# Moving sixteen small weight blocks, holding background steps by one block, and splitting a preparation step in a two-block float32 kernel

## The chip, the cores and the metric

One Trainium2 chip, one of its NeuronCores. The metric is the device time of one execution in microseconds (us); smaller is better. The core's engines work side by side, each through its own list of instructions in the order in which they were written: TensorE (PE, matrix products), VectorE (DVE), ScalarE (ACT), GpSimd (POOL) and SyncE (SP, which issues nearly all the loads here). They wait for one another through semaphores alone, so an instruction whose wait is not yet met holds everything behind it on its engine.

## What is computed

Two transformer blocks run one behind the other on 1024 tokens of width 1024, in float32. The lines below are the mixer and feed-forward parts of the first block that matter here (cut).

```python
def conformer_conv_mixer(glu_in, b_glu, w_dw, b_dw, g_ln, b_ln, w_conv_out, b_conv_out):
    ...
    u = jax.nn.silu(layer_norm(u, g_ln, b_ln))
    return u @ w_conv_out + b_conv_out

def dilated_attention_mixer(q, k, v, rel_bias_table, w_attn_out):
    ...
    alpha = jax.nn.softmax(jnp.stack(lses, axis=0), axis=0)
    o = jnp.einsum('gbsh,gbshd->bshd', alpha, jnp.stack(outs, axis=0))
    o = o.reshape(B, S, ATTN_OUT_W).astype(w_attn_out.dtype)
    return o @ w_attn_out
```

In the first block the two mixers' outputs are gated, added ("merged") and multiplied by a matrix called mix_out here; a SwiGLU feed-forward follows. The second block's norms are modulated: 6 x 1024 shifts and gains come from a context vector times a large matrix ("mod" here), two context columns in all. Its mixer is a gated delta rule, run over the tokens in both directions: within a tile of 128 tokens, in chunks of 64, a unit-triangular system made of keys, betas and decays is inverted, and a state (key width x value width for each head) is carried from tile to tile. Pooling, an output matrix (w_out) and a second feed-forward follow.

## The kernel before

Every float32 product is made of three products of rounded parts (hi x hi, lo x hi, hi x lo), so a weight block is split once into whi (a copy on ACT, L2099) and wlo (a subtraction on DVE, L2330), and one product of 128 x 128 by 128 x 512 costs three PE instructions.

A Python class, `Plan`, writes one list of steps ahead of time, and each engine's program walks that list in order; nothing is scheduled while the chip runs. What stands where on an engine is thus set by the order in which the plan's functions call `add`. Beside the main loops there are **background streams**: Python generators that write one small group of steps at each `yield`. `pump(n)` advances n of them in turn, and `finish_background()` pumps until all are empty. A main loop that calls `pump` after a weight block thereby places some background work behind that block on every engine.

**Weights.** One list of blocks (from `first_plan`, `second_plan`, `ffn_plan`) says in which order weights are taken. SP fetches them ahead, 512 KB for a full block, into three raw buffers, up to four blocks beyond the one in use. Most blocks are split into hi and lo and free their raw buffer then; a "mod" block is used unsplit and keeps its raw buffer until its products are done. `modulate()` handles one mod block: eight products with the context (16 PE records, `bank<-context,raw`, two columns wide) and one DVE addition. If the next block of the list isn't a mod block it does nothing.

**First mixing** (`first_mix_outputs`). Two streams come first and are drained by `finish_background()`: `conv_norm` (layer norm over channels of the convolution's output, half of the tokens: a 2 MB load into the tile conv, means by matmul, squares, root, and then for each of eight chunks a product with rs on DVE, an activation into half_hi on ACT and a subtraction into half_lo on DVE) and `merge` (for each of four token tiles, load the attention groups' sums, weigh and add them into the tile o, and turn o by PE into oT). Then, for each half of the tokens, eight pairs of blocks conv_out and attn_out are multiplied, and after each pair `modulate()` is called: the plan's list holds one mod block behind each pair, 16 in the two halves. The other 32 mod blocks lie in the first feed-forward.

**Row projections** (`project_rows`, used for mix_out, w_out and both feed-forwards' last matrix). The output's columns go in two halves, c = 0 and 1. In c = 0 each weight block's products for four token tiles are written (`rows`), then `pump(steps)`: three background steps after each of four blocks for mix_out and w_out, one after each of eleven blocks for the feed-forwards. What is left of the background is drained before c = 1, whose last two blocks go tile by tile (`rows_by_tile`, L1977). The background here is the next norm or, in mix_out of half 0, `conv_norm` for half 1.

**Delta rule** (`delta_rule`). Streams for ten tiles in each of two directions (d = 0, 1; names carry the direction's number): `front` makes the decayed lower triangle L of each tile and packs its 8 x 8 blocks to DRAM; `substitute` inverts these small blocks on DVE (the block rows: N, prod, X); `prepare(d, t)` doubles the inverses up to 128 (levels) and makes what the recurrence needs; `recur(d, t)` carries the state. `prepare` writes, in order: the load of keys and values into kv (on SP); `expand`, four POOL operations (W and T from the inverted blocks, kbe = keys times beta and decay, kv = values times beta); two levels, each with a POOL mask `C<-L,levels` (L1868), PE products with C and with Y, and DVE updates of W and T; `decay_again` (a decay tile, written into C); `prep_wu` (products W,kbe and kv,W; kdec on POOL); `prep_decay` (products ones,C, the exponential E, and qdT); `prep_mask` (an exponential into Y, masked) and `prep_attn` (queries times keys, masked into attnT on DVE, L2723). `recur` needs all of it. The level mask C is written by POOL, which serves both directions from one list.

## Time and profile before

| | us |
|---|---|
| median of 3 runs | 4278.88 |
| lowest and highest run | 4271.37, 4285.65 |
| the profiled execution | 4284.19 |
| its span in the trace | 4282.4 |
| PE busy in it | 3727.2 (87%) |
| DVE busy | 1998.7 (47%) |
| ACT busy | 1222.5 (29%) |
| POOL busy | 300.8 (7%) |
| mean granted PE clock | 0.922 of full |

The profiled execution is one run of its own; its times inside are us from the span's start. PE is the busiest engine and the chain that ended last is mostly PE, but a share over the whole span hides stages in which PE waits. The granted clock has two levels, half (1.2 GHz) and full (2.4 GHz); a mean between the two over a stretch says how much of it was run at either.

### The profile page before, as it was taken

How to read it: one execution, taken by the hardware profiler on the slowest of the kernel's cores; microseconds unless marked ns; L12 is line 12 of the kernel's file. 1: busy time of each engine (PE TensorE's matmuls, PEld its weight loads, DVE VectorE, ACT ScalarE, POOL GpSimd, SP SyncE). 2: the span in 40 equal slices, each digit the busy share in tenths (PEclk: the TensorE clock that was granted, in tenths of full speed). 3: DMA queues.
4: the chain of work that ended last, by engine and by line, in shares of the span. 5: the costliest groups of instructions: out<-in, count | busy, mean ns of one | idle time of the engine just before them, and what ended most of it. 6: DMA issues, size and time to landing. Idle time of an engine off the chain costs nothing. (4 is left out here: it accounts for less than half of the span.)

```text
span 4282.4 us, 44104 instructions
## 1 busy us (share of the span) xinstructions
PE 3727.2 (87%) x17841; PEld 3056.4 (71%) x17841; DVE 1998.7 (47%) x3446; ACT 1222.5 (29%) x1866; POOL 300.8 (7%) x374
## 2 busy tenths in 40 slices
PE   6799998898578999999998688567786789999998
PEld 5677877777366788888877567466775568877876
DVE  5654243434564533333343655545556444445542
ACT  3133232233333322322232433221121222223321
POOL 1000000000000000000000000133331000000000
PEclk9899898899789999999999889778898899999999
DMA  3512111111243533333333211211112322233322
GB/s 110 89 52 65 44 56 54 51 52 54 83 154 127 184 137 118 143 113 133 123 113 106 92 58 67 93 48 28 28 37 80 117 90 79 86 116 125 97 94 74
DMA packets 147918, 382.03 MB, mean 89 GB/s; under 512 B 46734, under 2 KB 49539, under 8 KB 147716
## 3 DMA queue, kind: packets, MB, share of 16 engines
q1 hardware_dynamic: 125204, 305.07, 21.5%
q0 software_dynamic: 22512, 74.14, 5.8%
q8 instruction: 142, 2.33, 0.2%
q14 instruction: 60, 0.49, 0.0%
HBM read 325.07 MB, written 54.07 MB: 89 GB/s over the span
## 5 line engine op out<-in xcount | busy, mean ns | idle before, releaser
L2330 DVE TENSOR_TENSOR wlo<-raw,whi 128x1024 fp32r<-128x1024 f32 (+1 forms) x421 | 504.0, 1202 | 941.0 <-ACT whi L2099 939.1
L1882 PE MATMUL bank<-half_hi,whi 128*128 128x512 f32 x1672 | 668.6, 400 | 11.7 <-DVE x L2502 7.5
L1882 PE MATMUL bank<-half_hi,wlo 128*128 128x512 f32 x1672 | 665.0, 398 | 0.0
L1882 PE MATMUL bank<-half_lo,whi 128*128 128x512 f32 x1672 | 664.1, 397 | 0.0
L2099 ACT ACTIVATE whi<-raw 128x1024 fp32r<-128x1024 f32 (+1 forms) x421 | 433.3, 1035 | 575.3 <-PE bank L1963 272.0
L1882 PE MATMUL bank<-h_hi,whi 128*128 128x512 f32 x1032 | 420.2, 407 | 3.0 <-DVE h_lo L2456 1.6
L1882 PE MATMUL bank<-h_hi,wlo 128*128 128x512 f32 x1032 | 412.9, 400 | 0.0
L1882 PE MATMUL bank<-h_lo,whi 128*128 128x512 f32 x1032 | 412.1, 399 | 0.0
L1882 PEld LDWEIGHTS bank<-half_hi,whi 128*128 128x128 f32 x1672 | 317.1, 190 | 86.1 <-issue 9.8
L1882 PEld LDWEIGHTS bank<-half_lo,whi 128*128 128x128 f32 x1672 | 317.0, 190 | 74.8 <-issue 0.5
L1882 PEld LDWEIGHTS bank<-half_hi,wlo 128*128 128x128 f32 x1672 | 316.1, 189 | 72.4
L2397 DVE SCALAR_TENSOR_TENSOR conv<-u,vec,conv 128x1024 f32<-128x1024 f32 x240 | 307.9, 1283 | 6.3
L1963 PE MATMUL bank<-whi,a_hi 128*128 128x512 f32 x640 | 257.0, 402 | 12.8 <-issue 12.8
L1963 PE MATMUL bank<-wlo,a_hi 128*128 128x512 f32 x640 | 254.5, 398 | 0.0
L1963 PE MATMUL bank<-whi,a_lo 128*128 128x512 f32 x640 | 254.2, 397 | 0.0
L1882 PEld LDWEIGHTS bank<-h_hi,whi 128*128 128x128 f32 x1032 | 198.7, 193 | 49.3 <-issue 3.7
L1882 PEld LDWEIGHTS bank<-h_hi,wlo 128*128 128x128 f32 x1032 | 198.0, 192 | 44.9
L1882 PEld LDWEIGHTS bank<-h_lo,whi 128*128 128x128 f32 x1032 | 198.7, 193 | 43.6 <-issue 0.5
L1882 PE MATMUL bank<-v,turned 128*128 128x65 f32 x560 | 100.8, 331 | 65.5 <-ACT turned L2156 65.0
L1963 PEld LDWEIGHTS bank<-whi,a_hi 128*128 128x128 f32 x640 | 121.3, 189 | 41.5 <-issue 13.7
L1882 PEld LDWEIGHTS bank<-v,turned 128*128 128x128 f32 x560 | 93.3, 246 | 78.5 <-ACT turned L2156 77.7
L1963 PEld LDWEIGHTS bank<-wlo,a_hi 128*128 128x128 f32 x640 | 121.0, 189 | 29.2
(378 smaller groups left out, 5450.5 us busy)
## 6 DMA issues: line engine op xcount, KB each, us to landing
raw<-in_t_ffn_in_dram SPq DMA_DIRECT2D x88, 512.0 KB, 4.5
raw<-in_t_up_dram SPq DMA_DIRECT2D x88, 512.0 KB, 3.5
raw<-in_t_mod_dram SPq DMA_DIRECT2D x48, 512.0 KB, 3.6
raw<-in_t_ffn_out_dram SPq DMA_DIRECT2D x44, 512.0 KB, 3.6
raw<-in_t_down_dram SPq DMA_DIRECT2D x44, 512.0 KB, 3.5
raw<-in_t_glu_dram SPq DMA_DIRECT2D x32, 512.0 KB, 3.6
raw<-in_t_qk_dram SPq DMA_DIRECT2D x24, 512.0 KB, 3.5
scratch_x<-x POOLq DMA_DIRECT2D x24, 512.0 KB, 4.4
```

The source lines that it names most:

```text
L1882: done = pe.matmul(out, lhsT, rhs, start=n == 0, stop=n == len(terms) - 1)
L1963: done = pe.matmul(st.banks[t][:, :], a, b, start=st.first and n == 0, stop=st.last and n == len(terms) - 1)
L2099: act.activation(st.hi, st.raw, ACT.Copy).then_inc(sems["weight_act"], 1)
L2330: dve.tensor_tensor(st.lo, st.raw, st.hi.bitcast(F32), ALU.subtract).then_inc(sems["weight_dve"], 1)
L2397: dve.scalar_tensor_tensor(st.acc, src, weight, st.acc, ALU.mult, ALU.add).then_inc(done, 1)
```

## The change

Three edits.

1. In `project_rows`, c = 0: no background step after the first weight block, and one more than before after each later one. For mix_out and w_out that is 0, 4, 4, 4 where it was 3, 3, 3, 3; for the feed-forwards' last matrix 0 and then ten times 2 where it was eleven times 1.

2. The 16 mod blocks of the first mixing move ahead of both halves' loops: in the plan's list they stand before the first conv_out, and in `first_mix_outputs` two background steps are pumped and then one background step and one `modulate()` in turn until the streams are empty. The fetches of those blocks move with them on SP, and each block's DVE addition on DVE.

3. In the delta rule `expand` keeps only W and T (two POOL operations); the products kbe and kv become a step of their own, `scale_rows`, written behind the first level's C. What makes the decay, the mask and attnT leaves `prepare` for a new stream, `attend(d, t)`, which may be written once the previous tile's recurrence of that direction is; it takes its decay tile from the ring A (two buffers, shared with `front`) in place of C, and builds its mask in attnT in place of Y. `recur` needs both streams.

The number of instructions stays the same on each engine but for a few rows.

```diff
@@ project_rows @@
                 if c == 0:
-                    self.pump(steps)
+                    self.pump(steps + 1 if k0 else 0)
@@ first_mix_outputs @@
         self.streams = [[conv_norm(0, free, u_ready[0])], [merge(0, oT_ready[0])]]
-        self.finish_background()
+        self.pump(2)
+        while any(self.streams):
+            self.pump()
+            self.modulate()
+        while self.mods < 2 * KD:
+            self.modulate()
@@ first_plan @@
+    plan += mods[:2 * KD]
+    mods = mods[2 * KD:]
     for _ in range(2):
         for j in range(KD):
             plan += column_blocks(a["t_conv_out"], "conv_out", [j * P])
             plan += column_blocks(a["t_attn_out"], "attn_out", [j * P], k=4)
-            plan.append(mods.pop(0))
@@ delta_rule, prepare @@
-            one = self.add("expand", g, pool=4, sem=g, m=m, free=latest(mfree), landed=landed, k3=k3, v3=v3, c_landed=c_landed,
+            one = self.add("expand", g, pool=2, sem=g, free=latest(mfree), c_landed=c_landed,
...
+                if lv == 0:
+                    mults = self.add("scale_rows", g, pool=2, sem=g, m=m, free=latest(mfree), landed=landed, k3=k3, v3=v3,
+                                     ready=latest(self.gates_ready, cols_ready), kbe_scale=by_row(bcol[:, d, t, :]),
+                                     vb_scale=by_row(self.beta[:, t, DH * d:DH * d + DH])).pool_done
...
-            again = self.add("decay_again", g, dve=1, sem=g, A=m["C"], free=[c_read], tri_in=wide(tri_in),
-                             decay=by_row(self.decay[:, t, DH * d:DH * d + DH]))
-            while outs_free[d] is None:
+            while t not in freed[d]:
                 yield
...
+            tmp_free[d] = latest(st.full, self.total(f"{g}_act", f"{g}_dve", f"{g}_pool"))
+            prepared[d][t] = latest(st.act_done, st.pool_done)
+
+        def attend(d, t):
+            while t not in turned_ready or t not in freed[d]:
+                yield
...
+            j, A, a_free = decays.next()
+            st = self.add("decay_again", g, dve=1, sem=g, A=A, free=latest(a_free), tri_in=wide(tri_in),
+                          ready=latest(self.gates_ready, consts), decay=by_row(self.decay[:, t, DH * d:DH * d + DH]))
...
-            prepared[d][t] = self.total(f"{g}_act", f"{g}_dve", f"{g}_pool")
+            attended[d][t] = self.total(f"{g}_act", f"{g}_dve")

         def recur(d, t):
-            while t not in prepared[d]:
+            while t not in prepared[d] or t not in attended[d]:
                 yield
...
-            outs_free[d] = outs_free_at[d]
+            at = order[d].index(t) + 1
+            if at < len(order[d]):
+                freed[d][order[d][at]] = outs_free_at[d]
...
         self.streams = [[turning], [making], [solving]] + [[prepare(d, t) for t in order[d]] for d in range(2)] + \
+                       [[attend(d, t) for t in order[d]] for d in range(2)] + \
                        [[recur(d, t) for t in order[d]] for d in range(2)]
```

The places that matter are shown as rows of an engine's list; a row is line, operation, output<-inputs (buffer numbers behind the names) and columns, and x8 stands for eight like it. Line numbers of after are higher by about 20.

PE at the start of the first mixing, before: conv,mean and square,mean are the layer norm, ident,o turns the merged tiles, half_hi is the first conv_out product.

```order
L1882 MATMUL bank<-conv_125,mean_63 128x512 x8
L1951 MATMUL bank<-square_1_135,mean_63 128x512
L1951 MATMUL bank<-square_1_136,mean_63 128x512
L1951 MATMUL bank<-square_1_135,mean_63 128x512
L1951 MATMUL bank<-square_1_136,mean_63 128x512
L1893 MATMUL bank<-ident_62,o_134 128x128 x4
L1951 MATMUL bank<-square_1_135,mean_63 128x512
L1951 MATMUL bank<-square_1_136,mean_63 128x512
L1951 MATMUL bank<-square_1_135,mean_63 128x512
L1951 MATMUL bank<-square_1_136,mean_63 128x512
L1893 MATMUL bank<-ident_62,o_134 128x128 x12
L1882 MATMUL bank<-half_hi_123,whi_0_58 128x512
```

After: the rows `context,raw` are mod blocks.

```order
L1903 MATMUL bank<-conv_125,mean_63 128x512 x8
L1903 MATMUL bank<-context_66,raw_0_51 128x2 x8
L1903 MATMUL bank<-context_66,raw_0_49 128x2 x8
L1972 MATMUL bank<-square_1_135,mean_63 128x512
L1972 MATMUL bank<-square_1_136,mean_63 128x512
L1972 MATMUL bank<-square_1_135,mean_63 128x512
L1972 MATMUL bank<-square_1_136,mean_63 128x512
L1903 MATMUL bank<-context_66,raw_0_50 128x2 x8
L1914 MATMUL bank<-ident_62,o_134 128x128 x4
L1903 MATMUL bank<-context_66,raw_0_51 128x2 x8
L1972 MATMUL bank<-square_1_135,mean_63 128x512
L1972 MATMUL bank<-square_1_136,mean_63 128x512
```

Four of the sixteen stand among the layer norm's means and squares and the first turn, and the other twelve follow in the same way, with the three remaining turns between them, ahead of the first half_hi row.

SP at the same place, before: raw are weight blocks, conv and sums what the two streams read, sg the gates.

```order
L1705 DMA raw_0_49<-in_t_attn_out_dram 128x512
L1705 DMA raw_0_50<-in_t_mod_dram 128x1024
L1705 DMA raw_0_51<-in_t_conv_out_dram 128x1024
L1726 DMA conv_125<-scratch_conv 128x8x512
L1722 DMA sums_132<-scratch_sums 128x528 x12
L1731 DMA sg_1_139<-scratch_gates 128x512 x2
L1722 DMA sums_132<-scratch_sums 128x528 x3
L1705 DMA raw_0_49<-in_t_attn_out_dram 128x512
```

After:

```order
L1743 DMA conv_125<-scratch_conv 128x8x512
L1739 DMA sums_132<-scratch_sums 128x528 x3
L1722 DMA raw_0_51<-in_t_mod_dram 128x1024
L1722 DMA raw_0_49<-in_t_mod_dram 128x1024
L1739 DMA sums_132<-scratch_sums 128x528 x3
L1722 DMA raw_0_50<-in_t_mod_dram 128x1024
L1722 DMA raw_0_51<-in_t_mod_dram 128x1024
L1722 DMA raw_0_49<-in_t_mod_dram 128x1024
L1722 DMA raw_0_50<-in_t_mod_dram 128x1024
L1739 DMA sums_132<-scratch_sums 128x528 x3
L1722 DMA raw_0_51<-in_t_mod_dram 128x1024
L1722 DMA raw_0_49<-in_t_mod_dram 128x1024
```

Where twelve loads of sums stood with no weight block between them, mod blocks now stand between, each of which waits for a raw buffer; the first conv_out block comes behind the last of them.

POOL in the delta rule, one pair of tiles (direction 1 and direction 0), before: W and T are the expanded inverses, kbe and kv the scaled rows, C a level's mask.

```order
L1861 TENSOR_TENSOR W1_4_248<-Wc12_4_290,own_4_225 128x512
L1861 TENSOR_TENSOR T1_4_247<-Tc12_4_289,own_4_225 128x512
L1863 TENSOR_TENSOR kbe1_4_249<-kv10_4_251,bcol_4_228 128x512
L1864 TENSOR_TENSOR kv10_4_251<-kv10_4_251,beta_0_68 128x512
L1861 TENSOR_TENSOR W0_4_243<-Wc02_4_282,own_4_225 128x512
L1861 TENSOR_TENSOR T0_4_242<-Tc02_4_281,own_4_225 128x512
L1863 TENSOR_TENSOR kbe0_4_244<-kv00_4_250,bcol_4_228 128x512
L1864 TENSOR_TENSOR kv00_4_250<-kv00_4_250,beta_0_68 128x512
L1868 TENSOR_TENSOR C1_4_245<-L0_4_231,levels_4_224 128x512
L1868 TENSOR_TENSOR C0_4_240<-L5_4_236,levels_4_224 128x512
```

After:

```order
L1878 TENSOR_TENSOR W1_4_248<-Wc12_4_290,own_4_225 128x512
L1878 TENSOR_TENSOR T1_4_247<-Tc12_4_289,own_4_225 128x512
L1870 TENSOR_TENSOR masked_4_268<-L3_4_234,own_4_225 128x512
L1878 TENSOR_TENSOR W0_4_243<-Wc02_4_282,own_4_225 128x512
L1878 TENSOR_TENSOR T0_4_242<-Tc02_4_281,own_4_225 128x512
L1889 TENSOR_TENSOR C1_4_245<-L0_4_231,levels_4_224 128x512
L1884 TENSOR_TENSOR kbe1_4_249<-kv10_4_251,bcol_4_228 128x512
L1885 TENSOR_TENSOR kv10_4_251<-kv10_4_251,beta_0_68 128x512
L1889 TENSOR_TENSOR C0_4_240<-L5_4_236,levels_4_224 128x512
L1884 TENSOR_TENSOR kbe0_4_244<-kv00_4_250,bcol_4_228 128x512
L1885 TENSOR_TENSOR kv00_4_250<-kv00_4_250,beta_0_68 128x512
```

Each direction's first C now stands ahead of the rows that read that direction's kv load; direction 0's C still stands behind direction 1's kbe and kv.

DVE in the delta rule, one tile, before: prod and X are the block rows of the substitution, attnT_4_256 belongs to direction 0, vn is the recurrence's first result.

```order
L2692 TENSOR_REDUCE X_4_270<-prod_276 128x5
L2689 TENSOR_TENSOR prod_276<-N_4_269,X_4_270 128x6x6
L2692 TENSOR_REDUCE X_4_270<-prod_276 128x6
L2689 TENSOR_TENSOR prod_276<-N_4_269,X_4_270 128x7x7
L2692 TENSOR_REDUCE X_4_270<-prod_276 128x7
L2689 TENSOR_TENSOR prod_276<-N_4_269,X_4_270 128x8x8
L2692 TENSOR_REDUCE X_4_270<-prod_276 128x8
L2723 TENSOR_TENSOR attnT_4_256<-Y_4_241,bank 128x512
L2728 TENSOR_TENSOR vn_4_258<-u_4_253,bank 64x512
L2728 TENSOR_TENSOR vn_4_265<-u_4_260,bank 64x512
```

After:

```order
L2686 TENSOR_REDUCE packed_4_266<-masked_268 128x64
L2686 TENSOR_REDUCE packed_4_267<-masked_268 128x64
L2743 TENSOR_TENSOR attnT_4_256<-attnT_4_256,bank 128x512
L2748 TENSOR_TENSOR vn_4_265<-u_4_260,bank 64x512
L2757 SCALAR_TENSOR_TENSOR state_4_230<-state_4_230,E_4_264,bank 128x128 x4
L2748 TENSOR_TENSOR vn_4_258<-u_4_253,bank 64x512
L2748 TENSOR_TENSOR vn_4_265<-u_4_260,bank 64x512
L2700 TENSOR_SCALAR N_4_269<-M_275 64x256
L2701 TENSOR_SCALAR N_4_269<-M_275 64x256
L2710 TENSOR_TENSOR prod_276<-N_4_269,X_4_270 128x1
```

The attnT of direction 0 now stands ahead of the block rows that it stood behind.

## Rows read from the trace of the kernel before

**Rows 1.** The page: span, engines' busy time, and the costliest group (mean ns, idle).
```profile
span 4282.4 us, 44104 instructions
...
PE 3727.2 (87%) x17841; PEld 3056.4 (71%) x17841; DVE 1998.7 (47%) x3446; ACT 1222.5 (29%) x1866; POOL 300.8 (7%) x374
...
L2330 DVE TENSOR_TENSOR wlo<-raw,whi 128x1024 fp32r<-128x1024 f32 (+1 forms) x421 | 504.0, 1202 | 941.0 <-ACT whi L2099 939.1
```

**Rows 2.** Windows: start:end length, busy us (records) by engine, clock, DMA share, GB/s.
```profile
1123.00:1208.60 85.60, 19.61 (x47) 8.51 (x48) 39.60 (x81) 31.38 (x44) 2.13 (x4) 0.66 0.26 90
1208.60:1294.00 85.40, 84.50 (x435) 71.19 (x433) 56.39 (x110) 21.03 (x32) 0.00 (x0) 0.98 0.57 195
```

**Rows 3.** Windows of the mod products alone (tile context), first mixing loop.
```profile
1208.60:1294.00 85.40, 14.72 (x128) 15.52 (x128) 0.00 (x0) 0.98 0.57 195
```

**Rows 4.** Timeline of PE, start of first mixing: start, us, line, what [idle before <-releaser].
```profile
1143.41 8.94 PE L1882 MATMUL bank<-conv,mean 128*128 128x512 f32 x16 [20.42 <-DMA conv<-scratch_conv]
...
1190.10 1.11 PE L1893 MATMUL bank<-ident,o 128*128 128x128 f32 x4 [21.93 <-DVE o L2453]
1207.91 1.12 PE L1893 MATMUL bank<-ident,o 128*128 128x128 f32 x4 [16.70 <-DVE o L2453]
```

**Rows 5.** Timeline of DVE in the same stretch, columns as in the last group.
```profile
1172.14 0.69 DVE L2470 TENSOR_TENSOR conv<-conv,rs 128x512 f32<-128x512 f32 x1
...
1174.98 0.69 DVE L2470 TENSOR_TENSOR conv<-conv,rs 128x512 f32<-128x512 f32 x1
...
1207.17 0.69 DVE L2453 TENSOR_TENSOR o<-o,sums 128x512 f32<-128x512 f32 x1
```

**Rows 6.** DMA issues: what, count, KB each, median us to landing.
```profile
raw<-in_t_mod_dram SPq DMA_DIRECT2D x48, 512.0 KB, 3.6
...
kv<-scratch_qkv SPq DMA_DIRECT2D x20, 512.0 KB, 4.2
```

**Rows 7.** Windows of the delta rule: seven pairs, the last pair, one half-clock piece.
```profile
2824.50:3175.90 351.40, 272.06 (x1797) 239.08 (x1796) 185.66 (x437) 60.31 (x101) 121.20 (x111) 0.84 0.13 32
...
3175.90:3210.80 34.90, 32.60 (x249) 28.66 (x249) 19.30 (x36) 7.17 (x12) 15.61 (x14) 1.00 0.10 33
2987.00:3004.00 17.00, 9.14 (x39) 8.36 (x40) 1.80 (x5) 0.60 (x1) 8.50 (x8) 0.50 0.00 2
```

**Rows 8.** Waits of PE in 2824.5 to 3175.9: us in total, times, longest.
```profile
PE bank L1887 <- POOL C L1868: 39.7, 7, 12.8
PE bank L1882 <- issue: 28.6, 11, 5.7
```

**Rows 9.** Timeline of POOL in one pair of the delta rule.
```profile
2976.63 1.05 POOL L1861 TENSOR_TENSOR W<-Wc,own 128x512 f32<-128x512 f32 x1 [2.00 <-DVE attnT L2723]
...
2987.54 1.04 POOL L1863 TENSOR_TENSOR kbe<-kv,bcol 128x512 f32<-128x512 f32 x1 [8.84 <-DMA kv<-scratch_qkv]
...
2993.55 2.49 POOL L1868 TENSOR_TENSOR C<-L,levels 128x512 f32<-128x512 f32 x2
```

**Rows 10.** Timeline of SP in the same pair: issue time, us that it spent.
```profile
2973.46 8.51 SPq L1753 DMA_DIRECT2D scratch_blocks<-packed  x2
2982.06 0.93 SPq L1771 DMA_DIRECT2D kv<-scratch_qkv  x2
```

**Rows 11.** Timeline of DVE in the next pair: first block row, and attnT behind them.
```profile
3032.61 0.55 DVE L2679 TENSOR_SCALAR N<-M 64x256 f32<-64x256 f32 x1
...
3038.68 0.69 DVE L2723 TENSOR_TENSOR attnT<-Y,bank 128x512 f32<-128x512 f32 x1
```

**Rows 12.** Timeline of PE in mix_out of half 0, rows with idle time.
```profile
1306.38 8.83 PE L1882 MATMUL bank<-conv,mean 128*128 128x512 f32 x16 [3.14 <-DMA conv<-scratch_conv]
...
1362.41 0.79 PE L1977 MATMUL bank<-whi,m_hi 128*128 128x512 f32 x1 [7.49 <-DVE wlo L2330]
```

**Rows 13.** The same in w_out of the second half.
```profile
3387.76 1.97 PE L1893 MATMUL bank<-ident,x 128*128 128x128 f32 x8 [9.07 <-DVE x L2348]
```

**Rows 14.** Timeline of DVE ahead of the wait in mix_out.
```profile
1361.13 2.96 DVE L2330 TENSOR_TENSOR wlo<-raw,whi 128x1024 fp32r<-128x1024 f32 x3 [0.25 <-ACT whi L2099]
```

More of the change, by code:

```diff
@@ L1381, in delta_rule @@
         tmp_free = [list(free), list(free)]
-        outs_free = [list(free), list(free)]
+        freed = [{order_of[0]: list(free)} for order_of in ([NT], [NT + 1])]
         o_ready = {}
         order = [[NT, NT + 1] + list(range(NT)), [NT + 1, NT] + list(range(NT - 1, -1, -1))]
-        prepared, lowers, inners = [{}, {}], [{}, {}], [{}, {}]
+        prepared, attended, lowers, inners = [{}, {}], [{}, {}], [{}, {}], [{}, {}]
         def wide(x):
@@ L1553, in prepare @@
             yield
-            read = list(st.full)
+            tmp_free[d] = latest(st.full, self.total(f"{g}_act", f"{g}_dve", f"{g}_pool"))
[3 more added lines that the diff above has]
+                yield
+            out, g, is_x, ofree = outs[d], f"attn{d}", t < NT, freed[d][t]
+            tri_in, strict = triangles(d)
+            j, A, a_free = decays.next()
+            st = self.add("decay_again", g, dve=1, sem=g, A=A, free=latest(a_free), tri_in=wide(tri_in),
+                          ready=latest(self.gates_ready, consts), decay=by_row(self.decay[:, t, DH * d:DH * d + DH]))
+            made = st.dve_done
@@ L1555, in prepare @@
             b1, f1 = self.take()
-            st = self.add("prep_decay", g, act=1, dve=1 if is_x else 0, sem=g, m=m, out=out, ofree=latest(ofree), is_x=is_x,
-                          a_done=again.dve_done, ones=ones[:, :], bank=self.bank[b1], bank_free=f1, full=self.full(b1),
+            st = self.add("prep_decay", g, act=1, dve=1 if is_x else 0, sem=g, A=A, out=out, ofree=latest(ofree), is_x=is_x,
+                          a_done=made, ones=ones[:, :], bank=self.bank[b1], bank_free=f1, full=self.full(b1),
@@ L1565, in prepare @@
                 self.release(b1, st.act_done)
-                read.append(st.full)
+                decays.free[j] = [st.full]
                 yield
                 b1, f1 = self.take()
-                st = self.add("prep_attn", g, dve=1, sem=g, m=m, out=out, ofree=latest(ofree), bank=self.bank[b1], bank_free=f1,
-                              full=self.full(b1), mask_done=st.dve_done,
+                st = self.add("prep_attn", g, dve=1, sem=g, out=out, bank=self.bank[b1], bank_free=f1, full=self.full(b1),
+                              mask_done=st.dve_done,
@@ L2050, in tensor_program @@
                 w.wait_ge(*token)
-            product(st.bank[:, :], [(st.ones, flat(st.m["C"]))]).then_inc(sems[st.full[0]], 1)
+            product(st.bank[:, :], [(st.ones, flat(st.A))]).then_inc(sems[st.full[0]], 1)
         elif kind == "prep_mask":
@@ L2301, in scalar_program @@
             w.wait_ge(*st.full)
-            for token in st.free:
+            for token in st.ofree:
                 w.wait_ge(*token)
-            act.activation(flat(st.m["Y"]), st.bank[:, :], ACT.Exp).then_inc(sems[f"{st.sem}_act"], 1)
+            act.activation(flat(st.out["attnT"]), st.bank[:, :], ACT.Exp).then_inc(sems[f"{st.sem}_act"], 1)
         elif kind == "recur_out":
@@ L2698, in vector_program @@
         elif kind == "decay_again":
-            for token in st.free:
+            for token in latest(st.free, st.ready):
                 w.wait_ge(*token)
@@ L2716, in vector_program @@
             w.wait_ge(f"{st.sem}_act", st.act + 1)
-            dve.tensor_tensor(st.m["Y"][:, :, :], st.m["Y"][:, :, :], st.tri_in, ALU.mult).then_inc(sems[f"{st.sem}_dve"], 1)
+            mask = st.out["attnT"][:, :, :]
+            dve.tensor_tensor(mask, mask, st.tri_in, ALU.mult).then_inc(sems[f"{st.sem}_dve"], 1)
         elif kind == "prep_attn":
@@ L2720, in vector_program @@
             w.wait_ge(*st.full)
-            for token in st.ofree:
-                w.wait_ge(*token)
-            dve.tensor_tensor(flat(st.out["attnT"]), flat(st.m["Y"]), st.bank[:, :], ALU.mult).then_inc(sems[f"{st.sem}_dve"], 1)
+            dve.tensor_tensor(flat(st.out["attnT"]), flat(st.out["attnT"]), st.bank[:, :], ALU.mult).then_inc(sems[f"{st.sem}_dve"], 1)
         elif kind == "recur_new":
```

24 lines of the change are left out of this document (12 added, 12 removed).

## The prediction, written before the changed kernel had run

> **What bounds the kernel now.** I read the page first, then windows, then the waits and timelines of the stages that the change touches. PE is busy for 3727 of 4282 us [rows 1], so the share says "PE-bound"; but the change doesn't touch the number of products, and all that it can win is the time in which PE stands idle or runs at the half clock. So each edit is priced in its own stage.
>
> *Start of the first mixing, 1123.0 to 1208.6.* PE is busy for 19.6 of 85.6 us [rows 2]. It waits for the conv load until 1143.4 and then for the merged tiles, 21.9 and 16.7 us before the last two turns [rows 4]. What comes last there is a DVE chain: conv_norm's chunks follow each other every 2.84 us [rows 5], each with an ACT step between, and the merge's tiles stand among them; the last o is at 1207.17 [rows 5], the first conv_out product a microsecond and a half later.
>
> *The mixing loops behind it.* In the first, PE is busy for 84.5 of 85.4 us [rows 2]. There PE is the limit, and 14.72 us of it are the eight mod blocks [rows 3], 1.84 us each.
>
> *Delta rule, 2824.5 to 3175.9.* Seven pairs of tiles take 351.4 us, 50.2 each, with PE busy for 272.1 at a mean clock of 0.84; the pair after them takes 34.9 us, with PE busy for 32.6 at full clock [rows 7]. That last pair costs 32.60/249 = 0.131 us for each PE record. The 1797 records of the seven pairs would take 235 us at that rate, so the 351 us are 235 of work, 37 lost to the half clock, and 79 of idle PE. Of the idle time 39.7 us are waits for POOL's C, 28.6 are "issue" (product with the state) [rows 8]; small ones make up the rest. POOL's C is late because POOL stands still for 8.84 us for the kv load between the first W, T and kbe, and writes the first C only at 2993.55, 17 us after the first W [rows 9]; kv itself is issued behind two pack stores that hold SP for 8.5 us [rows 10]. The "issue" waits are longest (5.7) where the attnT that recur needs stands behind a row of block rows on DVE, from 3032.6 to 3038.7 [rows 11].
>
> **The change part by part.**
>
> *Mods moved.* Removed from the two loops: 16 x 1.84 = 29.4 us of PE [rows 3], the second loop's eight at the same price, and since PE is the limit there it all counts, if nothing else becomes late: the DMA moves 195 GB/s and DVE is busy for 56.4 of 85.4 us [rows 2], and both lose the mods' share, so there is room. Added to the stage ahead: 16 blocks of PE work into 66 us of idle PE [rows 2], which is hidden even at the half clock (twice 29.4 is 59). Not hidden are the fetches and the DVE additions. Three blocks lie in the raw buffers when the stage begins; the other 13 are fetched one for one as a mod frees its buffer, 3.6 us to landing [rows 6], with three buffers to overlap in. On SP each such fetch stands ahead of the next tile's loads of sums and waits for PE; on DVE each mod's addition stands between the chain's steps and waits for its products. And the first conv_out block, loaded long before now, is fetched only when mod 14 has freed its buffer: landing 3.6 [rows 6], then the split. The trace of before doesn't show this chain, so bounds: at least 5.8 us (that landing, and an estimated 2.2 for the split, 1.2 of it for wlo [rows 1]), if all the rest hides; at most the 13 late mods at their own 1.84 us one behind the other, 23.9. A replay of the lists by hand gives 15, and the middle is the same; I take +15. Net 15 - 29.4 = **-14** (-24 to -5).
>
> What the row on SP shows [rows 10] is that a waiting store holds the loads behind it for 8.5 us. The Trainium skill (DMA: Bandwidth & Descriptors, Anatomy of one DMA — SWDGE (gpsimd) path) says why in general: DMA engines don't wait on semaphores, the wait happens on the issuing sequencer before dispatch. It speaks against this edit: sums loads would wait behind every mod fetch. By the hand replay that is in the 15; the third rival below prices it in full, from rows.
>
> *Preparation split.* W and T of both directions are now four operations of 1.05 ahead of the first C, which no longer waits for kv: it can start at 2976.6 + 4.2 = 2980.8 in place of 2993.6 [rows 9], 12.7 us earlier, more than the 9 to 13 us that PE waited. So the 39.7 us go; but not all of it stays won, since behind C come chains (C, product, ACT, product, DVE, twice) which the two directions and recur must fill. I put back 8 us, about one us for each pair. kv is needed only behind the first level, where it has landed: kbe was released at 2987.5, and the second level lies later than that. attnT moves ahead of the block rows: three waits of about 5.6 us shrink to 1.2, -13. What is added: the ones,A product now comes directly behind the second level's product, and waits for two DVE operations of 0.69 (W's update, the decay tile; the same shape in rows 5) and their hand-overs, about 1.7 in each of 7 pairs: +12. Idle time: -39.7 - 13 + 8 + 12 = -33. Half clock: its pieces follow the long gaps, as 2987 to 3004, where the clock stands at 0.50 behind the wait for C [rows 7, 9]. If 33 of 79 us of idle time go, 33/79 of the 37 is 15; I take -10, since gaps that are halved may still end in half clock. Sum **-43**, 44 us for a pair in place of 50. Bounds: every pair as the last one, with 3.6 us more for the front's products that it lacks, 7 x 38.5 = 270, which is -82 and not reached while a chain is waited for; I take -75. On the other side the kv wait comes back as another wait and -10 is left.
>
> By the granted clock the piece 2987 to 3004 is at its lower level, 1.2 GHz, behind a long wait, and the last pair, without such waits, at 2.4 GHz [rows 7]. The Trainium skill (TensorE: Matmul & The Clock Gate, HAM oscillation — how this bites in real kernels) says that bursts between idle gaps keep falling back; by that rule nothing of the 37 us would come back while gaps remain, and the term would be -33 in place of -43.
>
> *The hold.* The same background steps run, the first group one weight block later. In mix_out of half 0, conv,mean no longer waits 3.14 us for its load [rows 12], since the second block runs meanwhile, and the second group of squares follows the first directly; the chain behind them ends about 6 us earlier, and with it the wlo at 1361.1 [rows 14] that the by-tile blocks wait 7.49 us for [rows 12]: -6. In w_out's second half the 9.07 us wait for x behind the first block [rows 13] shrinks, as the next block runs first: -3. Against that, the turns come closer together behind each later block: in mix_out's second half the last tile's rows are loaded only two turns ahead, which costs a wait of about 5.5 (a load of some 4 us and the norm's steps), and the three feed-forward ends lose about 1 each: +8.5. Sum **0** (-10 to +8).
>
> **The sum.** -14 - 43 + 0 = -57. The profiled execution, 4284.2, would become 4227. It lies 5.3 above the median of the runs shown, 4278.9, so I set the forecast against the median: 4278.9 - 57 = **4222**.
>
> **The rivals.**
>
> 1. *The delta rule becomes PE-bound and keeps the full clock.* For it: the last pairs run so [rows 7]. Against: they have no front and no block rows between. Delta -75: total -89, 4190.
>
> 2. *The wait for kv only changes its name.* kv is still behind a pack store on SP, and direction 0's C still stands behind direction 1's kbe on POOL, which waits for kv; if that C is what PE needs next, the wait is where it was. Against: PE has direction 1's level and the recurrence to do in that time. Delta -10: total -24, 4255. This is also the case in which edit 3 doesn't do what it says.
>
> 3. *The mods go in single file.* If a fetch can't overlap the one ahead, 13 x (3.6 + 1.84) = 71 us must pass from the first mod at about 1152 on, and the loop starts at 1223 at the best, later by what DVE's own steps add: with half of its 39.6 us [rows 2], 1243, +34 in place of +15. Total -38, 4241. It cancels the edit from +29.4 on.
>
> 4. *Slower: the attention part closes the recurrence's loop.* `attend` starts only when the previous recurrence is written, and recur waits for it: A, ones,A, E, qdT, mask, attnT in a row on three engines. Its price is the longest wait that this hand-over has now, 5.7 us [rows 8], paid by each of the 20 tiles, as many as kv loads [rows 6]: 114 in place of 28.6, +85, less the 39.7 of C: +46; with -14 it is +32, 4311. It decides from (28.6 + 39.7 + 14)/20 = 4.1 us of wait for each tile. Against: the chain of one direction can run while PE does the other's levels, and part of it was behind the recurrence before, too.
>
> **How the numbers follow.** Chances: the forecast (-57, within 20) 0.52; rival 1 0.14; rival 2 0.15; rival 3 0.12; rival 4 0.07. A measurement of this kernel can tell about 0.3%, 13 us, from no change. Rival 2, with the other two terms at their worse bounds, falls within that, and a weak form of rival 4 too: within 0.3% 0.11; slower by more 0.06; faster by more 0.83. The range leaves out rival 4, the far half of rival 1 and the near end of rival 2: 4185 to 4262.
>
> **What would show it.** Right: the first conv_out product some 15 us later than 1208.7 and both mixing loops shorter by 14.7 each, with a period of some 8.3 us in place of 10.1; in the delta rule a pair from W to W at about 44 us, the wait for POOL's C nearly gone from the list, a mean clock over 0.84, and no attnT behind block rows; mix_out's wait for wlo shorter, and a new wait for x in its second half. Wrong: the first conv_out product past 1238, where edit 2 loses; pairs still at 50 us with a wait for kv, A or E in C's place; a wait before the state's product in every tile (rival 4).

## The result and the profile after

The changed kernel takes 4252.91 us (median of 5 runs, 4249.81 to 4259.65) against 4278.28 for the kernel before in the same runs: a ratio of 0.9945, 95% interval 0.9933 to 0.9958, or 25 us less. The forecast was 57 less. The time lies in the stated range and beside the second rival's 4255, but not by that rival's mechanism, as the stages show.

The page of after, its span and PE's busy time, as [rows 1] has them of before:

```profile
span 4250.1 us, 44103 instructions
...
PE 3740.1 (88%) x17841; PEld 3064.4 (72%) x17841; DVE 2006.6 (47%) x3446; ACT 1222.7 (29%) x1866; POOL 299.6 (7%) x374
```

PE is busy for 13 us more than before with the same products, so some of them ran slower; the span is shorter because PE stands idle less.

The table gives each stage's length in the profiled executions, from the first PE instruction of the stage to that of the next (the last stage: to its last product), read from the timelines (us; in brackets the difference from before). The profiled executions lie 32 us apart (4284.19 and 4251.93), 7 more than the medians. The last three columns are the kernel before with one edit alone, told of below.

| stage, from ... on | before | after | split alone | mods alone | hold alone |
|---|---|---|---|---|---|
| first mixing's start (conv,mean) | 65.3 | 85.1 (+19.8) | 66.7 (+1.4) | 84.9 (+19.6) | 66.7 (+1.4) |
| mixing loop, half 0 | 87.3 | 88.9 (+1.7) | 86.7 (-0.6) | 88.5 (+1.2) | 86.6 (-0.7) |
| mix_out, half 0 | 78.3 | 74.6 (-3.7) | 75.1 (-3.2) | 78.2 (-0.1) | 72.6 (-5.6) |
| mixing loop, half 1 | 89.7 | 72.0 (-17.7) | 89.7 (0.0) | 72.1 (-17.6) | 88.6 (-1.1) |
| mix_out, half 1 | 54.2 | 61.9 (+7.8) | 54.3 (+0.2) | 52.5 (-1.7) | 61.5 (+7.4) |
| first feed-forward | 807.8 | 814.5 (+6.7) | 807.8 (0.0) | 807.8 (0.0) | 814.8 (+7.0) |
| second block to the delta rule | 416.8 | 415.5 (-1.3) | 415.1 (-1.7) | 414.7 (-2.1) | 418.6 (+1.8) |
| delta rule | 522.4 | 470.0 (-52.4) | 466.2 (-56.2) | 510.7 (-11.7) | 519.1 (-3.3) |
| turns, w_out | 182.3 | 183.7 (+1.4) | 183.7 (+1.4) | 183.8 (+1.5) | 182.2 (-0.1) |
| second feed-forward | 817.7 | 821.3 (+3.6) | 818.2 (+0.4) | 818.6 (+0.8) | 821.2 (+3.5) |

So the delta rule gave 52 us; the moved mods cost 20 ahead of the loops, gave nothing in the first loop and 18 in the second; and the hold cost 18 in mix_out of half 1 and the feed-forwards for at most 4 in mix_out of half 0.

The stages as windows of after, columns as in [rows 2]: the start of the first mixing, its two loops, and seven pairs of the delta rule.

```profile
1125.40:1230.80 105.40, 67.29 (x306) 54.68 (x304) 43.12 (x99) 33.55 (x47) 2.13 (x4) 0.63 0.45 146
1230.80:1316.80 86.00, 75.48 (x306) 60.20 (x305) 56.89 (x103) 22.23 (x33) 0.00 (x0) 0.91 0.53 178
1394.40:1463.40 69.00, 68.96 (x288) 55.62 (x288) 44.95 (x67) 19.24 (x33) 3.20 (x6) 0.96 0.55 185
2838.70:3143.70 305.00, 256.79 (x1792) 224.34 (x1792) 192.87 (x436) 59.34 (x100) 119.30 (x111) 0.92 0.14 35
```

The second loop is full of PE work (68.96 of 69.00) and 18 us shorter. The first loop has lost 14.7 us of mod products, but PE now stands for 10.5 of its 86 us where it stood for 0.9 [rows 2], and the products that are left keep it busy for 5.7 us longer (75.5 against 84.5 - 14.7), at a mean clock of 0.91 where it was 0.98. Together these are about the 14.7 us that were to be won. In the delta rule the same seven pairs take 305.0 us in place of 351.4, with about as many PE records [rows 7]: 43.6 for a pair, forecast 44. By the sum of the prediction, the 305 are 235 of work, 48 of idle PE (305.0 - 256.8; 79 before) and 22 lost to the half clock (37 before).

*Start of the first mixing*, PE, as [rows 4]:

```profile
1145.82 9.22 PE L1903 MATMUL bank<-conv,mean 128*128 128x512 f32 x16 [20.02 <-DMA conv<-scratch_conv]
1154.88 3.63 PE L1903 MATMUL bank<-context,raw 128*128 128x2 f32 x32
...
1185.89 1.11 PE L1914 MATMUL bank<-ident,o 128*128 128x128 f32 x4 [0.67 <-DVE o L2474]
1186.80 13.65 PE L1903 MATMUL bank<-context,raw 128*128 128x2 f32 x64
1208.69 1.11 PE L1914 MATMUL bank<-ident,o 128*128 128x128 f32 x4 [8.24 <-DVE o L2474]
...
1226.70 1.11 PE L1914 MATMUL bank<-ident,o 128*128 128x128 f32 x4 [3.46 <-DVE o L2474]
1227.61 3.41 PE L1903 MATMUL bank<-context,raw 128*128 128x2 f32 x16
1230.88 0.77 PE L1903 MATMUL bank<-half_hi,whi 128*128 128x512 f32 x1
```

The mods are the rows of 16, 32 and 64 records, 16 for a block. Behind the turn at 1185.9 four of them take 13.65 us, 3.4 each, nearly twice the 1.84 of the loop [rows 3], at a granted clock of 0.50 (1186.8 to 1200.4); PE has room for them there. The distance from the turn of the third tile (1208.7) to that of the fourth (1226.7) is 18.0 us, as it was before (17.8 in [rows 4]). The fourth turn stands 80.9 us behind the first conv,mean where it stood 64.5 behind it [rows 4], so 16 of the 20 us lie ahead of the third turn; the other 3.4 are the last mod block's product, which stands between the last turn and the first conv_out product. DVE shows where the 16 come from, as [rows 5]:

```profile
1156.76 0.16 DVE L2384 TENSOR_TENSOR mod<-bank,vec 128x2 f32<-128x2 f32 x1 [8.44 <-PE bank L1903]
...
1170.28 0.16 DVE L2384 TENSOR_TENSOR mod<-bank,vec 128x2 f32<-128x2 f32 x1 [6.54 <-PE bank L1903]
...
1181.26 0.16 DVE L2384 TENSOR_TENSOR mod<-bank,vec 128x2 f32<-128x2 f32 x1 [6.18 <-PE bank L1903]
...
1204.06 0.15 DVE L2384 TENSOR_TENSOR mod<-bank,vec 128x2 f32<-128x2 f32 x1
...
1207.94 0.69 DVE L2474 TENSOR_TENSOR o<-o,sums 128x512 f32<-128x512 f32 x1
```

The first, third and fifth mod's additions (L2384) hold DVE for 8.44, 6.54 and 6.18 us: they wait for their products, which stand on PE behind conv,mean and behind the squares, and behind these additions on DVE wait the merge's weights, the subtraction of the means and the root. The later additions wait for nothing (1204.06), and from there the chain runs at its old pace.

*First mixing loop and the two mix_out stages.* One of three waits for the second merge's tile in the loop, the wait for wlo in mix_out of half 0, and the wait for x in mix_out of half 1:

```profile
1260.06 1.12 PE L1914 MATMUL bank<-ident,o 128*128 128x128 f32 x4 [4.22 <-DVE o L2474]
```

```profile
1379.29 0.79 PE L1998 MATMUL bank<-whi,m_hi 128*128 128x512 f32 x1 [6.90 <-DVE wlo L2351]
```

```profile
1493.24 1.12 PE L1914 MATMUL bank<-ident,x 128*128 128x128 f32 x4 [6.03 <-DVE x L2369]
```

In the first, o wasn't ready for its turn. The second was to shrink by the hold and is 6.90 in place of 7.49 [rows 12]; the wait for the conv load, 3.14 before, is gone. The third is the hold's: x, the next norm's last tile, is normed too late for its turn.

*Delta rule*, waits of PE in the seven pairs, as [rows 8]:

```profile
PE bank L1908 <- POOL C L1889: 21.8, 14, 3.3
PE bank L1903 <- DVE A L2722: 12.3, 7, 3.3
PE bank L1908 <- DVE A L2672: 9.0, 6, 1.7
...
PE bank L1903 <- issue: 1.8, 1, 1.8
```

Two lines of the same list before, the decay tile of the attention part, then in C (L2701), and that of the front (L2651):

```profile
PE bank L1882 <- DVE C L2701: 4.5, 3, 1.5
PE bank L1887 <- DVE A L2651: 4.2, 7, 1.1
```

The waits for C are down from 39.7 (longest 12.8) to 21.8 (longest 3.3), those named issue from 28.6 to 1.8. The decay tile of the attention part (L2722) is waited for 12.3 us in place of 4.5, the front's (L2672) 9.0 in place of 4.2. No attnT is waited for behind block rows any more, and the wait before the state's product that rival 4 feared in every tile isn't there.

### The profile page after: what moved, and what is told of

Read it like the earlier page. It is cut to its first block, busy times and chain, and to the rows that moved or that the text cites. A ratio compares the mean times of both kernels' runs of the same rounds, so it can differ in the third digit from the quotient of the medians.

```text
span 4250.1 us, 44103 instructions
## 1 busy us (share of the span) xinstructions
PE 3740.1 (88%) x17841; PEld 3064.4 (72%) x17841; DVE 2006.6 (47%) x3446; ACT 1222.7 (29%) x1866; POOL 299.6 (7%) x374
## 3 DMA queue, kind: packets, MB, share of 16 engines
q1 hardware_dynamic: 125204, 305.07, 21.8%
## 4 chain that ended last, share of the span: by engine, by line
PE 52%; DVE 11%; DMA 3%; ACT 3%; issue 2%; POOL 1%; SPq 0%; POOLq 0%; DVEq 0%; ACTq 0%
PE bank L1903 33%; PE bank L1984 12%; PE bank L1908 4%; DVE acc L2599 1%; PE bank L1914 1%; DMA x<-scratch_x 1%; DMA scratch_x<-x 1%; DVE wlo L2351 1%; DVE prod L2710 1%; ACT whi L2120 1%; DMA raw<-in_t_conv_out_dram 1%; PE bank L1998 1%; PE bank L2000 1%; PE bank L1999 1%; ACT junk L2139 0%
## 5 line engine op out<-in xcount | busy, mean ns | idle before, releaser
L1903 PE MATMUL bank<-v,turned 128*128 128x65 f32 x560 | 103.7, 338 | 64.5 <-ACT turned L2177 64.0
```

The lines of the kernel that those rows point to most:

```text
L1903: done = pe.matmul(out, lhsT, rhs, start=n == 0, stop=n == len(terms) - 1)
```

## The experiments

**Each edit alone.** The three kernels are the kernel before with one edit of the change, whose diff stands ahead.

The preparation split:

> The kernel before with edit 3 alone (the preparation split; no mod block moved, no step held). Theory 1 (the delta rule gave what it was priced at, and the other two edits together lost some 20 us of it): about 4278 - 53 = 4225, delta rule from its first key transposition to its last product 53 us shorter than before, nothing else changed by more than 3 us. Rival (part of the 53 us in the changed kernel came from the delta rule starting later or from another edit): above 4240.

Measured: 4231.84 us, 0.9884 (0.9871 to 0.9898), which is 50 us less than the kernel before on the same chip. The first theory holds; the delta rule, 56 us shorter in the profile, is where the gain lies (table). mix_out of half 0, which this kernel doesn't touch, is 3.2 us shorter, a measure of how much that stage varies.

The mods:

> The kernel before with edit 2 alone (16 mod blocks ahead of the mixing loops). Theory 1 (the stage ahead grows by 19, the first loop gains nothing since the second merge's turns then wait for DVE, the second loop gains 15 to 19): between -1 and +6 against before, 4277 to 4284. Rival, the prediction's term: -14, 4264. In the trace: first conv_out product 19 us later than before's distance, loop of half 0 85 us as before, loop of half 1 about 70 in place of 88.

Measured: 4282.66 us, 1.0002 (0.9993 to 1.0012). Stage ahead +19.6, first loop +1.2, second -17.6: the first theory holds. The prediction's -14 falls.

The hold:

> The kernel before with edit 1 alone (no background step behind the first weight block, one more behind the others). Theory 1: mix_out of half 0 6 us shorter, mix_out of half 1 9 longer, the three feed-forward ends with background 3 each longer, w_out about 1 longer: +8 to +14, about 4290. Rival, the prediction's term: 0, 4278.

Measured: 4297.17 us, 1.0037 (1.0025 to 1.0049), 15 us more. mix_out of half 0 is 5.6 us shorter, near the theory's 6, but with the split alone it is 3.2 shorter without being touched; mix_out of half 1 is 7.4 longer, the first feed-forward 7.0, the second 3.5. One of the waits in the first feed-forward's end, which the kernel before doesn't have, and the one in mix_out:

```profile
1821.64 0.66 PE L1893 MATMUL bank<-ident,x 128*128 128x128 f32 x4 [2.47 <-DVE x L2348]
```

```profile
1488.11 1.11 PE L1893 MATMUL bank<-ident,x 128*128 128x128 f32 x4 [6.03 <-DVE x L2348]
```

Both are turns that wait for rows which the same group of background steps only begins to load.

**A hold without the fourth step.**

```diff
-                    self.pump(steps)
+                    self.pump(0 if k0 == 0 and steps > 1 else steps)
```

> The kernel before with a hold of another form: in mix_out and w_out 0, 3, 3, 3 background steps (none behind the first block, no extra step behind the others), the feed-forward ends as before. Theory 1 (the loss of the hold is the fourth step in a group, which puts the last tile's rows load and its turn into one group, and the first rows load with the first turn in the feed-forward ends): mix_out of half 1 within 2 us of before in place of +9, the feed-forward ends unchanged, mix_out of half 0 shorter by some 3 to 6: -3 to -8 in all, about 4273. Rival (any step held back costs, because the background then ends later): mix_out of half 1 +5 or more, total above 4283.

Measured: 4285.36 us, 1.0009 (1.0001 to 1.0018). The feed-forwards are back at 807.8 and 817.7, so two steps in one group are what cost there. But mix_out of half 1 is still 7.1 us longer, and w_out 3.4: for those my theory falls and its rival holds. The wait has moved:

```profile
1483.19 0.66 PE L1893 MATMUL bank<-ident,x 128*128 128x128 f32 x4 [1.84 <-DVE x L2348]
...
1498.26 0.76 PE L1963 MATMUL bank<-whi,m_hi 128*128 128x512 f32 x1 [7.63 <-DVE half_lo L2360]
```

The turn waits for 1.84 in place of 6.03, but then the products of c = 1 wait 7.63 us for half_lo, the last turn's last result on DVE, which frees its bank: four banks hold the outputs of c = 0, and c = 1 takes the other four. Before, the background's last step stood ahead of the fourth block, whose 5.5 us covered most of that, and c = 1 waited 2.1. With the fourth step the loss stands at the turn (6.03) and c = 1 waits 2.2; without it, at c = 1. Either way holding the background by a block costs some 7 us here.

**Where the mods' 20 us come from.** Two kernels move only the eight mod blocks of the second loop; the first loop keeps its own. They differ in one number, the background steps ahead of the first mod: 9 (late) or, as in the change, 2 (early).

```diff
-        self.finish_background()
+        self.pump(9)
+        while any(self.streams):
+            self.pump()
+            if self.mods < KD:
+                self.modulate()
+        while self.mods < KD:
+            self.modulate()
```

> The kernel before with eight mod blocks (those of the second loop) moved ahead of the loops, one behind each background step from the tenth on, thus behind the layer norm's squares and root; the first loop keeps its own eight. Theory (the 19 us that the stage ahead grew by come from the first mods' additions on DVE, which stand ahead of the softmax weights, the means' subtraction and the root, and wait for products queued behind conv,mean and the squares; later ones hide between the chunks): stage ahead +3 us at most, first loop as before, second loop -15 to -18: 4282 - 14 = 4268 or below. Rival (every mod costs its fetch or its product at the half clock wherever it stands): stage ahead +9 or more, total within 8 us of before.

> The same eight blocks, but from the third background step on, where the changed kernel began. Theory (DVE waits for the first mods): the stage ahead grows by 16 to 19 us although only half as many blocks stand in it; the second loop gives 15 to 18 back; total within 5 us of before. Rival (a price for each mod): stage ahead +9 to +10, total about -6.

Measured: late 4257.20 us, 0.9949 (0.9935 to 0.9962); early 4278.93, 0.9997 (0.9983 to 1.0010). The stage ahead takes 67.1 us with the late eight (+1.8) and 83.2 with the early eight (+17.9); the second loop is 17.7 and 17.6 shorter in both, the first loop unchanged. DVE of the early one, and PE of the late one:

```profile
1156.51 0.16 DVE L2369 TENSOR_TENSOR mod<-bank,vec 128x2 f32<-128x2 f32 x1 [8.26 <-PE bank L1888]
...
1169.94 0.16 DVE L2369 TENSOR_TENSOR mod<-bank,vec 128x2 f32<-128x2 f32 x1 [6.44 <-PE bank L1888]
...
1180.87 0.16 DVE L2369 TENSOR_TENSOR mod<-bank,vec 128x2 f32<-128x2 f32 x1 [6.12 <-PE bank L1888]
```

```profile
1142.95 8.98 PE L1888 MATMUL bank<-conv,mean 128*128 128x512 f32 x16 [20.08 <-DMA conv<-scratch_conv]
...
1168.29 11.55 PE L1888 MATMUL bank<-context,raw 128*128 128x2 f32 x64
1190.86 1.11 PE L1899 MATMUL bank<-ident,o 128*128 128x128 f32 x4 [11.02 <-DVE o L2459]
1191.77 13.65 PE L1888 MATMUL bank<-context,raw 128*128 128x2 f32 x64
1208.88 1.12 PE L1899 MATMUL bank<-ident,o 128*128 128x128 f32 x4 [3.47 <-DVE o L2459]
```

The early eight show the same three waits as after. The late eight take 11.55 and 13.65 us of PE between the turns and hardly delay them: the last turn stands 65.9 us behind the first conv,mean where it stood 64.5 behind it [rows 4]. So the rival, a price for each mod by its fetch or its product, falls. The 18 us are the price of beginning early, and the trace puts them at the additions for which DVE waits; the additions weren't moved without their products.

**What holds the first loop without mods.** Edit 2 alone, with the second half's merge left out; attn_out of half 1 uses the first half's tiles instead.

```diff
-        self.streams = [[merge(1, oT_ready[1])]]
+        self.streams = []
...
-                b2, two = self.project("attn_out_mm", None, HALF, self.column_terms(block, oT[half], 4, slice(0, HALF)),
-                                       [block.ready, oT_ready[half]])
+                b2, two = self.project("attn_out_mm", None, HALF, self.column_terms(block, oT[0], 4, slice(0, HALF)),
+                                       [block.ready, oT_ready[0]])
```

> The kernel with the 16 mod blocks moved (edit 2 alone), with the second half's merge left out (the second half of the tokens multiplies the first half's merged attention, so its output is another one). Theory (in the first loop the second merge's tiles, each a load of sums, the weighing on DVE and a turn, take 13 to 14 us one behind the other, and the mod products had covered them): the first loop 68 to 72 us in place of 88. Rival (the loop without mods is held by its weights' fetches or splits): 80 or more.

The output of this kernel is another one; it serves for the loop's time alone. Measured, in one execution: the first loop takes 71.8 us. Its window, without the wait of 3 us ahead of mix_out that ends it:

```profile
1232.80:1301.70 68.90, 68.85 (x289) 55.59 (x289) 37.07 (x48) 17.91 (x24) 0.00 (x0) 0.97 0.52 172
```

PE is busy for 68.85 of 68.90 us: without the merge neither the weights' fetches nor their splits hold it, and the rival falls. With the merge and without mods, in the kernel with edit 2 alone, the merge's turns come 12.6 to 13.7 us apart, the last three with a wait:

```profile
1246.77 0.60 PE L1898 MATMUL bank<-ident,o 128*128 128x128 f32 x4
...
1259.38 1.12 PE L1898 MATMUL bank<-ident,o 128*128 128x128 f32 x4 [3.67 <-DVE o L2458]
...
1273.04 1.12 PE L1898 MATMUL bank<-ident,o 128*128 128x128 f32 x4 [3.19 <-DVE o L2458]
...
1286.27 0.98 PE L1898 MATMUL bank<-ident,o 128*128 128x128 f32 x4 [2.76 <-DVE o L2458]
```

Before, they were 10.5 to 11.5 us apart with mod products between and a single wait of 0.8. So the mods in the first loop were the cover of the second merge, and taking them away wins nothing until that merge is shorter or elsewhere.

**Which half of the split counts.** The first kernel moves only kbe and kv behind the first C (`scale_rows`, `expand` with two operations), the second only moves the attention part to its stream; both are the diff of edit 3 with the other half left out.

> The kernel before with half of edit 3: kbe and kv scaled behind the first level's C, but the attention part left in prepare and its tiles in C and Y. By the prediction's terms the wait for POOL's C is the larger part: delta rule -25 to -35 us, waits for C under 20 us, waits named issue still near 28. Rival (what held the pairs was the attention part's place, and C only comes to wait for something else): less than -12.

> The other half of edit 3: the attention part in a stream of its own, on ring A and attnT, but expand still with its four POOL operations and its wait for kv ahead of the first C. By the prediction's terms: -5 to -15 us, with the waits for C still near 40. Rival (the attention part's place is what held the pairs): -25 or more.

Measured: 4226.20 us, 0.9875 (0.9859 to 0.9891) for the first; 4315.61, 1.0082 (1.0062 to 1.0101) for the second, slower than before. Neither figure was in its theory's bounds: the first half is the whole gain (51 us against the 50 of both halves), and the second costs 38 us alone (4315.61 against 4277.47) and wins nothing on top of the first. The whole delta rule of the first, then of the second, which is 466.2 us long with both halves and 522.4 before:

```profile
2743.20:3209.00 465.80, 377.68 (x2721) 335.05 (x2720) 269.33 (x620) 95.03 (x160) 177.63 (x161) 0.92 0.15 41
```
```profile
2743.00:3294.40 551.40, 398.39 (x2728) 355.42 (x2728) 279.12 (x620) 94.79 (x160) 175.71 (x160) 0.84 0.13 35
```

The waits of the first, then of the second, in the same seven pairs, and one of POOL's waits in the second:

```profile
PE bank L1889 <- issue: 26.1, 11, 5.7
PE bank L1894 <- POOL C L1875: 9.6, 11, 3.4
```

```profile
PE bank L1896 <- POOL C L1877: 83.7, 11, 14.3
PE bank L1891 <- DVE A L2710: 11.5, 7, 2.5
PE bank L1896 <- DVE A L2660: 9.0, 6, 1.7
PE bank L1891 <- issue: 1.8, 1, 1.8
```

```profile
2989.39 1.04 POOL L1872 TENSOR_TENSOR kbe<-kv,bcol 128x512 f32<-128x512 f32 x1 [8.77 <-DMA kv<-scratch_qkv]
```

The first takes the waits for C from 39.7 to 9.6 us and leaves the issue waits at 26.1. The second takes the issue waits to 1.8 and gets 11.5 and 9.0 of waits for A for it, and C at 83.7. C still stands behind the kv load there, which is why its wait doesn't fall; why it grows past the 39.7 of before, where kbe waited as long (8.84 [rows 9]), isn't shown. With both, in after, C is 21.8, A 12.3 and 9.0, and issue 1.8: what the attention stream wins at attnT it gives back at A and at C. PE's idle time in the seven pairs comes to 47 us with the first half alone and 48 with both.

**The pieces that paid, together.** `scale_rows` and the late eight, no hold; and the same with 0, 4, 4, 4 steps in mix_out of half 0 alone.

```diff
@@ the second of the two, project_rows and its call @@
-                    self.pump(steps)
+                    self.pump(steps if steps != 4 else 4 if k0 else 0)
...
-                ..., gain, work, gain_ready, steps=3)
+                ..., gain, work, gain_ready, steps=4 if half == 0 else 3)
```

> The kernel before with the two pieces that paid alone: kbe and kv scaled behind the first level's C (attention part left in prepare), and the second loop's eight mod blocks moved behind the layer norm's root (the first loop keeps its eight); no step held. Theory (the two lie in different stages and add up): -53 and -15 to -20, about 4205 to 4212 against 4278. Rival (they share a gain, as the delta rule's length also varies between runs of the same delta code): 4225 or more.

> The last kernel with the hold in mix_out of half 0 alone, where the background is the layer norm for half 1: 0, 4, 4, 4 there, all other places as before. Theory (only this place gained from the hold): mix_out of half 0 3 to 6 us shorter than in the kernel without it, total 3 to 6 below it. Rival (the gain there was only between runs): the same within 2.

Measured: 4208.85 us, 0.9841 (0.9820 to 0.9861), and 4210.12, 0.9841 (0.9822 to 0.9861). The two pieces add up, 71 us less than before, where the change gives 25. The hold in that one place makes no difference that can be measured; its stage is 76.5 us against 79.4, within what the same stage varies between the other kernels (74.9 to 79.4).

**What stays open.** The three edits alone give -50, 0 and +15, a sum of -35, against -25 for the change. In the table the differences of the three add up, stage by stage, to that of after within 3 us, but for mix_out of half 0 (5 us) and the delta rule (19 us), which also differs between kernels that didn't touch it. Windows of it for the kernel before, mods alone, and the one with a merge left out (same delta code):

```profile
2742.60:3265.00 522.40, 399.19 (x2721) 353.29 (x2720) 268.88 (x620) 95.11 (x160) 177.60 (x161) 0.85 0.14 37
```
```profile
2744.40:3255.10 510.70, 383.25 (x2722) 339.76 (x2721) 270.51 (x620) 94.89 (x160) 177.93 (x161) 0.89 0.14 37
```
```profile
2726.90:3224.30 497.40, 376.49 (x2722) 339.40 (x2721) 276.76 (x620) 94.98 (x160) 176.21 (x161) 0.87 0.14 38
```

With the same list, 2721 or 2722 PE records and 121 to 127 us in which PE isn't busy (length less busy), the delta rule takes 497 to 522 us, since PE is busy for 376 to 399. That is more than the missing 10 us. From the first to the second the mean clock rises from 0.85 to 0.89 as the busy time falls, so that less of the work ran at the half clock. But the third has the least busy time at 0.87, between the two. So the clock as the cause of the missing 10 us is argued, not shown, and one profile of each kernel can't tell what belongs to the kernel and what to the execution.

## Why the prediction was wrong, and where it was right

*The split, -43 forecast: right.* The seven pairs are 46 us shorter, the stage 52 in the profiles, and the runs of the split alone 50. Idle PE was to fall by 33 and fell by 31. Inside that, C was to end at +8 us in place of 39.7 and ended at 21.8, and the attnT waits were to lose 13 of 28.6 and lost 27. The two misses are 14 us each and cancel: that the idle time came out so near is in part luck. The waits for A were to add 12 and added 8 at the attention part and 5 at the front. The half clock was to give back 10 of 37 and gave 15, in a stage whose busy time differs by as much between kernels with the same delta code. The Trainium skill (TensorE: Matmul & The Clock Gate, HAM oscillation — how this bites in real kernels) tells of bursts that fall back to the slow clock, each behind a long wait. The prediction read it as if any gap did that, by which nothing would have come back while gaps remain. Gaps remain, but short ones: the longest wait for C fell from 12.8 to 3.3 us, and the mean clock rose from 0.84 [rows 7] to 0.92. So the trace agrees with the section, and not with that reading of it.

*The mods, -14 forecast, 0 measured.* Two steps failed. First: "it all counts, if nothing else becomes late". I looked for what could become late among the DMA and DVE's busy share, and not in the other stream: the second merge was hidden behind the very products that were taken away. The price is the 14.7 us that were to be won there, and 1 to 2 more. Secondly the stage ahead: +15 forecast, +19.8 measured, inside the bounds, but for another reason than either bound. I priced fetches and the last mods; 16 of the 20 us come from the first ones, by the DVE queue, and 3.4 from the last one's product. Rival 3, the mods in single file, is not it either: the late eight delay the last turn by 1.4 us. What the prediction said of DVE ("each mod's addition stands between the chain's steps and waits for its products") was right, but had no price of its own.

*The hold, 0 forecast, +15 measured.* The term that failed most is "the three feed-forward ends lose about 1 each": they lost 10.5 in all, 3.5 each. A group of steps that both loads and uses rows has the load's latency in it; the prediction saw this for mix_out, where its +5.5 was 7.4, and not for the feed-forward ends. The -3 in w_out didn't come either: where the waits for x were 9.07 [rows 13] and 3.04, they are 4.29, 3.44 and 5.45 in after, and the stage is no shorter. The -6 in mix_out of half 0 isn't shown. The stage is 5.6 us shorter with the hold alone, but kernels without it vary from 74.9 to 79.4 there, and the wait for wlo that was to shrink fell by 0.6 only.

*The sum.* By the edits alone, -14 was 0 (14 missing), 0 was +15 (15 missing) and -43 was -50 (7 too many): 22 of the 32 us between forecast and result. The other 10 are the open ones above.

## What to carry to other kernels

Work that fills an engine may be the cover of a chain on the others; before moving it away from a stage where that engine is full, ask what the next-slowest chain there would take without it. A short instruction that is moved ahead on a busy queue must be priced by its wait, not by its duration: eight blocks begun seven background steps later cost 2 us in place of 18. And of a change in several parts each is worth its own run: here one half of one part was worth 51 us and the whole change 25.

## What the runs showed of the chip

Over the delta rule, the same list of instructions with 121 to 127 us of idle PE took 497 to 522 us, at mean granted clocks from 0.85 to 0.89. Mod products of two columns took 1.84 us for a block where the loop around them ran at 0.98, and 3.4 us for a block in a stretch of the stage ahead of it that ran at the lower level, 1.2 GHz, throughout, though PE was busy for all of it:

```profile
1186.80:1200.40 13.60, 13.60 (x65) 13.56 (x64) 7.81 (x12) 9.07 (x12) 0.00 (x0) 0.50 0.70 215
```
